# Casting expert matrices in 512 packets of 4,096 bytes instead of 64 of 32,768

**Trace summary.** How to read it: one execution, slowest core, us unless ns; L and a number is a source line. 1 busy time by engine, 2 the same in 40 slices (tenths; PEclk the granted TensorE clock), 3 DMA queues, 4 the chain that set the end, 5 groups by cost and what they waited for, 6 DMA issues and landing times.

```text
span 3052.1 us, 42657 instructions; the slowest of 8 cores (2982.8 to 3052.1 us)
## 1 busy us (share of the span) xinstructions
PE 2424.0 (79%) x15160; PEld 1410.2 (46%) x15160; DVE 1117.7 (37%) x1988; ACT 1045.1 (34%) x1819; POOL 498.0 (16%) x588
## 2 busy tenths in 40 slices
PE   1399879887778777769989994977889899787876
PEld 1244434333333333324434444755667676565654
DVE  1636544245556656631111463311222222221211
ACT  3115422256666666631101222322323233222321
POOL 1000000011011111010000002413232423232311
PEclk9577767778999989979999996988989999898987
DMA  9979998179998887297997548998999898999996
GB/s 201 159 129 186 181 129 155 41 87 136 132 124 118 130 115 102 59 136 129 150 140 133 156 167 218 197 210 211 200 212 222 204 223 195 176 161 171 170 172 114
DMA packets 87453, 476.85 MB, mean 156 GB/s; under 512 B 40440, under 2 KB 40824, under 8 KB 59024
## 3 DMA queue, kind: packets, MB, share of 16 engines
q0 software_dynamic: 73056, 420.46, 79.4%
q1 hardware_dynamic: 14192, 53.65, 5.8%
HBM read 880.49 MB, written 161.60 MB: 341 GB/s over the span
## 4 chain that ended last, share of the span: by engine, by line
PE 39%; DMA 37%; ACT 8%; issue 7%; DVE 6%; POOL 1%; DVEq 0%; another core or an unknown queue 0%; ACTq 0%; POOLq 0%; SPq 0%
DMA D_out<-big 25%; PE ps L470 19%; PE ps L1259 5%; DMA big<-D_w_up_e 4%; PE ps L1858 4%; PE ps L2251 3%; DMA big<-D_x_ctx 3%; DMA big<-D_w_pab 2%; DMA big<-D_xs,big 2%; PE ps L1543 1%; PE ps L1544 1%; ACT big L2282 1%; DMA big<-D_w_head 1%; PE ps L1563 1%; PE ps L1558 1%
## 5 line engine op out<-in xcount | busy, mean ns | idle before, releaser
L470 PE MATMUL ps<-big 128*128 128x512 bf16 (+3 forms) x2880 | 679.5, 398 | 41.1 <-DMA big<-D_w_pab 15.5
L2251 PE MATMUL ps<-big 128*128 128x256 bf16 x4992 | 594.7, 283 | 117.0 <-DVE big L2311 65.4
L2251 PEld LDWEIGHTS ps<-big 128*128 128x128 bf16 x4992 | 503.5, 101 | 212.5 <-issue 133.5
L470 PEld LDWEIGHTS ps<-big 128*128 128x128 bf16 (+2 forms) x2880 | 283.7, 104 | 412.1 <-issue 205.3
L2282 ACT ACTIVATE big<-ps,big 128x256 bf16<-128x256 bf16 x624 | 288.8, 596 | 429.3 <-PE ps L2231 429.3
L2311 DVE SCALAR_TENSOR_TENSOR big<-ps,big 128x512 f32<-128x512 f32 x312 | 220.9, 747 | 355.5 <-DMA D_out<-big 277.7
L2265 PE MATMUL ps<-big 128*128 128x512 bf16 x1248 | 288.2, 386 | 9.8 <-ACT big L2282 7.8
L1259 PE MATMUL ps<-big 128*128 128x512 bf16 x1024 | 277.1, 409 | 12.6 <-DMA big<-D_w_head 6.5
L2304 DVE TENSOR_TENSOR big<-ps,big 128x512 bf16<-128x512 f32 x78 | 53.9, 692 | 535.5 <-PE ps L2251 437.0
L2185 POOL DMA_INDIRECT D_out<-big x78 | 124.7, 1598 | 679.5 <-DVE big L2311 462.3
L2265 PEld LDWEIGHTS ps<-big 128*128 128x128 bf16 x1248 | 121.3, 100 | 160.3 <-issue 33.3
(11 more groups left out here) (319 smaller groups left out, 2575.7 us busy)
## 6 DMA issues: line engine op xcount, KB each, us to landing
big<-D_w_down_e POOLq DMA_DIRECT2D x22, 2048.0 KB
big<-D_w_gate_e POOLq DMA_DIRECT2D x21, 2048.0 KB
big<-D_w_up_e POOLq DMA_DIRECT2D x21, 2048.0 KB
big<-D_w_ada POOLq DMA_DIRECT2D x12, 2048.0 KB, 25.0
big<-D_w_ada POOLq DMA_DIRECT2D x24, 1024.0 KB, 22.5
D_bf_up<-D_w_up_e POOLq DMA_DIRECT2D x11, 2048.0 KB, 50.1
D_bf_gate<-D_w_gate_e POOLq DMA_DIRECT2D x11, 2048.0 KB, 58.3
big<-D_bf_up POOLq DMA_DIRECT2D x11, 2048.0 KB
```

The lines of the kernel that those rows point to most:

```text
L470: i = pe.matmul(bank(b)[0:m, 0:n], w[:, kc, m0:m0 + m], rhs[:, kc, t0:t0 + n], start=(kc == 0), stop=(kc == nk - 1))
L2251: i = pe.matmul(bank(b)[:, h * CAP:(h + 1) * CAP], w[:, kc, fc * 128:(fc + 1) * 128], xgT[s % 2][:, kc, :], start=(kc == 0), stop=(kc == K ...
```

**Timings so far.**

- time, median of 3 runs (lowest to highest): 3029.46 us (3026.64 to 3052.32)
- profiled execution: time / span of its slowest core: 3053.67 us / 3052.1 us
- spans of the 8 cores: 2982.8 to 3052.1 us
- granted TensorE clock, by core: 0.875 to 0.898
- TensorE matmul busy: 2424.0 us, 79% of the span
- DMA packets and bytes: 87,453, 476.85 MB, 156 GB/s
- packets of the software queue (that of GpSimd's issues): 73,056, 420.46 MB

**Task.**

```python
def reference(x, c, positions, ...):
    cond = jax.nn.silu(c)
    mod = cond @ w_ada[l] + b_ada[l]
    sh_a, sc_a, gt_a, sh_m, sc_m, gt_m = jnp.split(mod, 6, axis=-1)
    h = rmsnorm(x, norm_mix_g[l]) * (1.0 + sc_a) + sh_a
    x = x + gt_a * hybrid_mixer(h, ...)          # attention, mLSTM, projections, w_out
    h = rmsnorm(x, norm_ffn_g[l]) * (1.0 + sc_m) + sh_m
    x = x + gt_m * hier_moe(h, ...)

def hier_moe(h, w_group, ..., w_gate_e, w_up_e, w_down_e):
    ...
    hg = jnp.einsum('td,edf->tef', t, w_gate_e[sl])      # 32 experts, 2048 x 512 each
    hu = jnp.einsum('td,edf->tef', t, w_up_e[sl])
    act = jax.nn.silu(hg) * hu * comb[:, sl, None]
    out = out + jnp.einsum('tef,efd->td', act, w_down_e[sl])
```

**Patch.** The same rows of the f32 matrix go to the same places of the bf16 copy. Both sides of the transfer are written with the row within a group of four as the outer index and the group as the next one, so that a piece of the transfer is one row: 2,048 numbers, 4,096 bytes at the destination. Before, both sides were contiguous over the whole matrix and were cut into 64 pieces of 32,768 bytes. The number of casts, their order and the places where they are issued stay.

```diff
         def experts_bf16_pool(g, first, n):
             for i in EARLY[first:first + n]:
                 e, k = divmod(i, 3)
-                src = (w_ge, w_ue, w_de)[k][e * 512:(e + 1) * 512, :]
-                dst = wb_d[k][e * 128:(e + 1) * 128, :].rearrange("p (a n) -> (p a) n", a=4)
+                src = (w_ge, w_ue, w_de)[k][e * 512:(e + 1) * 512, :].rearrange("(p a) n -> a p n", a=4)
+                dst = wb_d[k][e * 128:(e + 1) * 128, :].rearrange("p (a n) -> a p n", a=4)
                 g.dma_start(out=dst, in_=src).then_inc(*J("conv", i))
```

**Outcome.** New time over old: 1.0181, so slower.

The changed kernel takes 3090.77 us (median of 4 runs, 3081.83 to 3100.46) against 3029.46 us before (median of 3). The ratio of the means is 1.0181, 95% interval 1.0109 to 1.0252. It is slower, by 55 us by the means, with 33 to 77 us in the interval; whether by more than 2% stays open. (In all comparisons here, runs in which the cores of a die showed a lower clock, 0.78 to 0.86, and took some per cent longer are left out, of all kernels.)

What follows compares the result with a forecast made beforehand. The prediction took TensorE to bound the kernel in the head and projection stages. From 3029.5 us it subtracted 7 us of waits for w_head and w_pab, giving 3022 us, with a range from 2990 to 3050 us.

Steps and rivals of the forecast that it cites:

- TensorE bounds both stages, nothing waits for a cast directly, and a cast costs time only by standing ahead of w_head or w_pab.: Head and projection stages: TensorE busy 577.9 of 758 and 341.5 of 362 us; casts delay only weights queued behind them.
- Eight casts were counted in the projections: Of the 32 casts, eight were placed in the projection stage from 1343 to 1705 us, the others in the head stage.
- The bytes stay the same, there are only eight times as many pieces, and these let the weights behind a cast through sooner, if anything.: Casts: same bytes, eight times as many pieces, each an eighth as long; some sign that weight loads get through sooner.
- The loads of w_ada have pieces of 4,096 bytes too and land in 25.0 us.: w_ada loads move 2,048 KB in 4,096-byte pieces in 25.0 us, casts land in 35.3 to 58.3; such pieces seem not dear.
- A third of the 22 us of waits is won, 7 us.: Heads and projections: TensorE waited 6.5 us for w_head and 15.5 us for w_pab; a third taken as gained, 7 us.
- Slow side: a fixed cost per piece keeps the engines busy for longer, 3128 us.: Memory-to-memory pieces have a fixed cost, each cast keeps engines 10 us longer, waits for w_head and w_pab grow: about 3128 us.
- The sum: Slow side: 32 casts want 320 us more, idle DMA time in both stages is 221 us, 99 us become waits.
- The expert stage is unchanged.: Expert stage, 1177 us with DMA at 0.94, reads the same layout and is unchanged.

**Why the prediction was wrong.**

The prediction was 3022 us (2990 to 3050), with 0.74 for a change within 1%. The kernel took 3090.77 us, 1.8% more than before (ratio of the means). The main cause is this: the rewritten access puts an index of 4 steps outermost, and a cast then runs on 4 of the 16 DMA engines. A single cast of the projection stage lands after 53 us instead of 32, the load of w_pab (the weights of a column block) issued 20 us behind it waits on those four engines, and TensorE waits for w_pab 66.5 us instead of 17.6 us on the median core. That is the 48.6 us by which the projection stage grew. With the index of 4 steps and the old packets of 32,768 bytes the stage grew by 47.6 us; with 16 steps and the new packets of 4,096 bytes by only 4.5 us.

- *TensorE bounds both stages, nothing waits for a cast directly, and a cast costs time only by standing ahead of w_head or w_pab.* This held. The wait that made the loss is the one for w_pab (17.6 to 66.5 us). That for w_head, the weights of a head, grew too (28.5 to 44.5 us over the whole kernel), but it was 37.4 us with the casts of the heads left in their old form, and it differs among the cores of the kernel before (15.5 to 42.1 us), so at most a part of that growth can be put down to the change. Eight casts were counted in the projections; there are seven, which changes nothing.
- *The bytes stay the same, there are only eight times as many pieces, and these let the weights behind a cast through sooner, if anything.* This is the step that failed. It took for granted that the pieces spread over all 16 engines as before, and looked at the size of a piece only. The order of the indices in the diff was in plain sight: "a p n" with 4 steps of a. The packets under way at once were mostly 16 before, 4 after, and with 8 and 16 outer steps 8 and 16. The Trainium skill states this as a rule ("DMA: Bandwidth & Descriptors", section "Why a DMA increments its semaphore by 16 and not by 1"): a transfer's number of engines is the largest one up to 16 that divides the slowest dimension of both sides. By that rule these casts get 4, 8 and 16 engines, and the trace agrees in all three. What it did to the weights behind a cast is seen in the run with 4 steps and the old large packets: 96 of the 128 packets of a w_pab issued 20 us behind a cast began within 14 us, and the other 32 not before 27 us.
- *The loads of w_ada have pieces of 4,096 bytes too and land in 25.0 us.* True, but they have the 128 partitions outermost. The comparison was right about the size and blind to the shape. Small packets alone are indeed nearly free for the kernel: with 16 outer steps it took 3043.11 us, 0.4% over the two runs of the kernel before beside it and inside the 3026 to 3052 us of all that kernel's runs counted here.
- *A third of the 22 us of waits is won, 7 us.* The wrong sign; smaller packets brought no shorter wait for w_pab in any run (20.5 us with 16 outer steps, 17.6 us before).
- *Slow side: a fixed cost per piece keeps the engines busy for longer, 3128 us.* The waits named there were the right ones, the mechanism was not. The engines are on average not busier but less busy: 0.64 of the time in the projections against 0.83. The sum compared the work with the idle time of all engines together, and this time of 16 engines on average says nothing about four of them.
- *The expert stage is unchanged.* It held: 1169.8 and 1162.8 us.

Why do 25 casts in the heads cost 6.7 us and seven in the projections 48.6 us? In the first two heads four are issued together, and together they fill the engines. In the 40 us after the first four were issued the DMA share of the changed kernel was 0.99, as before (0.99):

```profile
606.00:646.00 40.00, 31.49 (x132) 13.80 (x135) 27.47 (x43) 25.28 (x39) 5.54 (x10) 0.87 0.99 113
```

That speaks for successive casts going to different groups of four. The run with 4 outer steps and large packets shows it by number: in the 45 us from 3 us after the issue, mostly 16 large packets were under way at once for the first group of four casts (32.7 us), 12 for a group of three (24.6 us at the fourth head), 8 for the two of the last head (26.8 us) and 4 for a single cast (40.7 us), and the same four numbers came out on all 8 cores. The same section of the Trainium skill says that, for transfers on fewer than 16 engines, a software queue takes them from a cursor that moves on round the 16; these numbers agree. So most heads leave four engines free of casts, and only a single cast loads four of them and no others. What the 6.7 us of the heads are made of was not isolated. They also appear with 16 outer steps (+6.0 us) and not when the heads' casts keep their old form (-0.1 us), so they are not tied to the four engines alone.

**What to carry to other kernels.**

When an access pattern of a DMA is rewritten, read its outermost index first: in these casts its 4, 8 and 16 steps meant 4, 8 and 16 engines, and that cost more than the size of the packets did. A longer landing time beside a lower mean DMA share was the sign here of a transfer that sits on few engines, and a count of tiny packets that nobody asked for was another. The damage is done to what is queued behind it. Here it was large where the transfer stood alone with the next load 20 us behind it, and small where several went out together.

**What was not expected of the hardware.**

- By the counts, each engine that has no part in such a transfer gets a 4-byte packet for each packet of an engine that has: 1,536, 512 and 0 for each cast of small packets with 4, 8 and 16 outer steps, and 192 for one of large packets with 4. GpSimd's issue rises with the sum of both: 0.51 us for 64 packets, 0.64 us for 256, 0.65 us for 512, 0.82 us for 1,024 and 1.10 us for 2,048.
- Casting 32,768 bytes from memory to memory took one engine 3.70 us in one packet in the kernel before (mean of 2,048 packets, median over the cores, which range from 3.48 to 4.38). An estimate for eight of 4,096 bytes, from the packets of that size over and above those of the kernel before: 8 x 0.58 = 4.6 us with 16 outer steps, and 8 x 0.42 = 3.3 us in the changed kernel, where fewer engines work at once.
- In the projections such a packet took 3.5 us with 16 engines on the cast and 2.6 us with four (medians over the cores). An estimate from these: sixteen engines did the 64 packets in 4 x 3.5 = 14 us and four in 16 x 2.6 = 42 us, so a quarter of the engines gave a third of the rate. The landing times, 32 and 54 us, are longer because a cast first stands behind other loads: on the profiled core of the kernel before, its first packet began 9 to 24 us after its issue.
